# Context rows, residual rows and filter constants loaded in pieces, and a dozen small steps in other slots

## The diff under test

The context rows (ctxT) are loaded in four pieces, each with a semaphore of its own, the first before the first weights of E and the others after the loads of units 0 to 2; the first half of the residual rows (x1T) follows in two pieces after units 3 and 4, and the second half after unit 3 of F, where it was unit 1. The filter constants, five loads in a row behind the second unit of G, now go out one or two at a time up to the first unit of H. Of the modulation tiles E holds four (was six) and F six (was four); the last tile of OA and OB's seven comes one unit earlier. The scaling of the context rows goes around three slots at the end of E to F. The steps from S_LV on to S_OUT (recurrence), the second sine of the filters, the transposes, roots and means of the mix, and the neighbourhood attention move by one to four slots, and the transposes of the Fourier and Hyena outputs use two PSUM banks in turn.

```diff
--- before.py
+++ after.py
@@ -75,10 +75,10 @@
 
 for _u in range(1, 33):
     ada_tile_at(_u, -1)
-for _n in ("GB", "E"):
-    for _u in (0, 1, 2, 4, 5, 6):
+for _n, _us in (("GB", (0, 1, 2, 4, 5, 6)), ("E", (0, 1, 5, 6))):
+    for _u in _us:
         ada_tile_at(U0[_n] + _u, -2, 2048)
-for _u in range(0, 8, 2):
+for _u in range(1, 7):
     ada_tile_at(U0["F"] + _u, -2, 20480)
 for _u in range(8):
     ada_tile_at(U0["G"] + _u, -2, 24320)
@@ -91,11 +91,12 @@
     ada_tile_at(U0["IQ"] + _u, -2, 8192)
 for _u in (4, 5, 6, 7):
     ada_tile_at(U0["IQ"] + _u, -2, (21504, 20480))
-for _u in range(0, 14, 2):
+for _u in (0, 2, 4, 6, 8, 10, 11):
     ada_tile_at(U0["OA"] + _u, -2, (21504, 20480))
 for _u in range(1, 32, 2):
     ada_tile_at(U0["L"] + _u, -2, 22528)
-HOP_F, HOP_IH, HOP_J, HOP_IQ, HOP_Y = 44, 56, 63, 66, 69
+CT_OF = {_s: _k for _k, _s in enumerate([*range(START["E"] + 20, START["F"]), *range(START["F"] + 3, START["F"] + 7)])}
+HOP_F, HOP_IH, HOP_J, HOP_IQ, HOP_Y = 42, 56, 63, 66, 69
 
 
 CLOSE = [(0, 15, SH1, ADA_SLOT[15]), (16, 31, SC1, ADA_SLOT[31]), (32, 47, G1, START["F"] + 26), (48, 63, SH2, START["J"] + 8),
@@ -127,7 +128,7 @@
 TURN_AT = {(U0["IB"] + 1 + _n // 2, 2 * (_n % 2)): _n for _n in range(8)}
 TURN_AT.update({(U0["VA"] + 1 + _n // 2, 1 + 2 * (_n % 2)): 8 + _n for _n in range(4)})
 
-CONV_AT = {(U0["IH"] + 1 + _n // 2, 2 * (_n % 2)): _n for _n in range(12)}
+CONV_AT = {(U0["IH"] + 1 + _n // 2, 1 + _n % 2): _n for _n in range(12)}
 
 
 PL_AT, _k = {}, 0
@@ -137,14 +138,14 @@
     _k += _m
 
 
-S_SIG, S_F, S_LN, S_ONE, S_SCAN, S_DIST, S_QB, S_LV = 16, 17, 19, 20, 21, 29, 32, 34
-S_BEXP, S_KD, S_KDT, S_OUT = 64, 68, 74, 84
+S_SIG, S_F, S_LN, S_ONE, S_SCAN, S_DIST, S_QB, S_LV = 16, 17, 19, 20, 21, 29, 32, 35
+S_BEXP, S_KD, S_KDT, S_OUT = 65, 69, 75, 85
 S_QN = START["VA"] + 2
 S_NK, S_IX, S_TOP, S_IX1, S_TOP1, S_AT, S_Y = 92, 121, 129, 133, 141, 146, 167
 
 
 
-S_CQ, S_CT, S_CX, S_X1, S_SIN = START["E"] + 10, START["E"] + 20, START["F"] + 3, START["G"] + 6, START["G"] + 2
+S_CQ, S_CX, S_X1, S_SIN = START["E"] + 10, START["F"] + 3, START["G"] + 6, START["G"] + 2
 S_G2 = CLOSE[5][3] + 3
 S_FIL = START["IH"] + 1
 S_Z = START["IF"] + 3
@@ -152,7 +153,7 @@
 S_FD = START["J"] + 12
 S_FLIP = START["IQ"] + 9
 S_FH = START["IQ"] + 14
-NA_AT = {a: START["IQ"] + 16 + a + (4 if a >= 12 else 0) for a in range(16)}
+NA_AT = {a: START["IQ"] + 17 + a + (3 if a >= 12 else 0) for a in range(16)}
 NA_OF = {s: a for a, s in NA_AT.items()}
 S_NN = START["OA"] + 7
 
@@ -455,17 +456,23 @@
             for name, c0 in (("KA", C_KA), ("QA", C_QA), ("VA", C_VA), ("ZB", C_ZB), ("ZA", C_ZA), ("GA", C_G), ("GB", C_G + 2048)):
                 for i in range(NU[name]):
                     load(w_in, U0[name] + i, c0 + UC * i)
+
+            def load_context(g):
+                sp.dma_start(ctxT[:, 4 * g:4 * g + 4, :], A["ctxT"][:, 4 * g:4 * g + 4, :]).then_inc(S(f"x_in{g}"), 16)
+
+            sp.wait_ge(S("y_lo_set"), 4)
+            load_context(0)
             for i in range(8):
                 load(w_br, U0["E"] + i, UC * i)
-                if i == 1:
-
-                    sp.wait_ge(S("y_lo_set"), 4)
-                    sp.dma_start(ctxT, A["ctxT"]).then_inc(S("x_in0"), 16)
-                    sp.dma_start(x1T[:, 0:8, :], A["xT"][:, 0:8, META:T]).then_inc(S("xt_in"), 16)
+                if i < 3:
+                    load_context(i + 1)
+                elif i < 5:
+                    k = 4 * (i - 3)
+                    sp.dma_start(x1T[:, k:k + 4, :], A["xT"][:, k:k + 4, META:T]).then_inc(S("xt_in"), 16)
 
             for i in range(8):
                 load(w_o, U0["F"] + i, UC * i)
-                if i == 1:
+                if i == 3:
 
                     sp.wait_ge(S("ada_acc"), ada_done(HOP_F))
                     sp.dma_start(x1T[:, 8:16, :], A["xT"][:, 8:16, META:T]).then_inc(S("xt_in"), 16)
@@ -485,11 +492,16 @@
 
                     sp.wait_ge(S("pl_lo"), 32)
                     sp.wait_ge(S("ada_sum"), 1)
-                    for dst, src in ((w3[0:64, :], A["hy_w3_2"].rearrange("a k n -> (a k) n")), (kF, A["k_F"]), (kG, A["k_G"]),
-                                     (win, A["k_win"]), (bias_row[0:1, :], A["hy_bias_2"].rearrange("a b n -> a (b n)"))):
-                        sp.dma_start(dst, src).then_inc(S("fil_in"), 16)
+                    sp.dma_start(w3[0:64, :], A["hy_w3_2"].rearrange("a k n -> (a k) n")).then_inc(S("fil_in"), 16)
+                if i == 2:
+                    sp.dma_start(kF, A["k_F"]).then_inc(S("fil_in"), 16)
+                if i == 3:
+                    sp.dma_start(kG, A["k_G"]).then_inc(S("fil_in"), 16)
             for i in range(4):
                 load(w_in2, U0["H"] + i, 2048 + UC * i)
+                if i == 0:
+                    sp.dma_start(win, A["k_win"]).then_inc(S("fil_in"), 16)
+                    sp.dma_start(bias_row[0:1, :], A["hy_bias_2"].rearrange("a b n -> a (b n)")).then_inc(S("fil_in"), 16)
             for i in range(6):
                 load(w_in2, U0["IH"] + i, 3584 + UC * i)
             for i in range(2):
@@ -961,8 +973,7 @@
 
                 g = s - S_CQ
                 if 0 <= g < 4:
-                    if g == 0:
-                        act.wait_ge(S("x_in0"), 32)
+                    act.wait_ge(S(f"x_in{g}"), 32)
                     if g >= 2:
                         act.wait_ge(S("sq_add"), g - 1)
                     nc.scalar.activation(rx(sq_c[:, min(g, 1), :], 4), ctxT[:, 4 * g:4 * g + 4, :], ACT.Square).then_inc(S("x_sq"), 1)
@@ -999,7 +1010,7 @@
             def filters(s):
 
                 for i, (src, dst) in enumerate(((hid0, hid0), (hid, hid))):
-                    if s == S_SIN + 2 + 4 * i:
+                    if s == S_SIN + 2 + 8 * i:
                         act.wait_ge(S("sin_arg"), i + 1)
                         nc.scalar.activation(dst[0:64, :], src[0:64, :], ACT.Sin).then_inc(S("sin"), 1)
                 for o in range(2):
@@ -1052,8 +1063,8 @@
                     row_norm(2 + t, y2f[:, t, :], 512, t512)
                 g = s - S_FH
                 if 0 <= g < 4:
-                    pair_hi(g, 8 + 2 * g, o_hi[:, 2 * g:2 * g + 2, :], 6)
-                g = s - S_NN - 3
+                    pair_hi(g, 8 + 2 * g, o_hi[:, 2 * g:2 * g + 2, :], 6 + g % 2)
+                g = s - S_NN - 4
                 if 0 <= g < 4:
                     pair_hi(4 + g, 2 * g, f_hi[:, 2 * g:2 * g + 2, :], 4 + g % 2)
 
@@ -1129,7 +1140,7 @@
                 if c == START["L"]:
                     squares(c, 1, "OB", sqx_o, sum_o)
                 early_planes(c)
-                if c == START["L"] + 3:
+                if c == START["L"] + 4:
                     root(1, root2)
                 kt = c - S_X2 - 1
                 if 0 <= kt < 16:
@@ -1295,7 +1306,7 @@
                 p = u % 2
                 dve.wait_ge(S("mm"), C0[u + 1])
                 if i % 4 == 0:
-                    dve.wait_ge(S("xt_in"), 16 + 4 * i)
+                    dve.wait_ge(S("xt_in"), 48 if i else 32)
                 for h in range(2):
                     c = x1T[:, 2 * i + h, :]
                     m = v.tensor_tensor(c, c, ps[2 * p + h][:, 0:256], ALU.add)
@@ -1669,8 +1680,8 @@
                     dve.wait_ge(S("pl_hi"), 16 + kt + 1)
                     v.scalar_tensor_tensor(c_lo[:, kt, :], ctxT[:, kt, :], modC[:, kt:kt + 1], c_hi[:, kt, :].bitcast(F32), ALU.add, ALU.subtract)\
                         .then_inc(S("pl_lo"), 1)
-                kt = s - S_CT
-                if 0 <= kt < 16:
+                kt = CT_OF.get(s)
+                if kt is not None:
                     v.scalar_tensor_tensor(ctxT[:, kt, :], ctxT[:, kt, :], gains[:, 16 + kt:17 + kt], invc, ALU.mult, ALU.mult).then_inc(S("pl_tmp"), 1)
 
             def inverse(k, dst, src):
@@ -1705,7 +1716,7 @@
             def filters(s):
 
                 for i, d in enumerate((hid0[0:64, :], hid[0:64, :])):
-                    if s == S_SIN + 1 + 4 * i:
+                    if s == S_SIN + 1 + 8 * i:
                         n = t512[0:64, 0:256]
                         dve.wait_ge(S("mlp_in"), 16 * 6)
                         dve.wait_ge(S("fm_mm"), i + 1)
@@ -1867,7 +1878,7 @@
                 if c == START["L"] + 1:
                     sums(START["L"], 1, "OB", sqx_o, sum_o)
                 early_planes(c)
-                if c == START["L"] + 4:
+                if c == START["L"] + 5:
                     inverse(1, inv2, root2)
                 kt = c - S_X2
                 if 2 <= kt < 18:
@@ -2198,7 +2209,7 @@
                     pe.wait_ge(S("mlp_in"), 16 * 6)
                     pe.wait_ge(S("x_root"), 3)
                     mm(ps[4][0:64, 0:256], w12[0:33, 0:64], kz[0:33, 0:256], start=True, stop=True).then_inc(S("fm_mm"), 1)
-                if s == S_SIN + 4:
+                if s == S_SIN + 8:
                     pe.wait_ge(S("sin"), 1)
```

(10 more changed lines are left out.)

## The program it belongs to

```python
# first layer: projections, two branches, gates, output projection, residual
p = jnp.einsum('btnc,ncd->btnd', y, w_branch)            # stage E
g = jax.nn.sigmoid(gates.reshape(B, T, N_BRANCH, D))
merged = jnp.sum(g * p, axis=2)
h = x + merged @ w_out                                   # stage F
# second layer
mod = (silu(c) @ ada_w + ada_b)[:, None, :]              # 96 tiles of 1 MB, "ada"
mod_c = silu(c_ctx) @ ada_w + ada_b
h = modulate(rmsnorm(x, norm1_g), sh1, sc1)
hc = modulate(rmsnorm(ctx, norm1_g), csh1, csc1)         # context rows
q, k, v, f, hy = split_projection(h @ w_in)              # G, IH, IF, J, IQ
kc, vc = jnp.split(hc @ w_in[:, NA_WIDTH:3 * NA_WIDTH], 2, axis=-1)
a = neighbourhood_attention(heads(q), heads(k), heads(v), heads(kc), heads(vc), rpb)
y = merge_groups(a, fourier_mix(f),
                 hyena_mix(hy, conv_w, conv_b, hyena_kernel_spectrum(L, *filt), bias), g)
x = x + g1 * (y @ w_out)                                 # OA, OB
x = x + g2 * conv_gated_mlp(modulate(rmsnorm(x, norm2_g), sh2, sc2), *ffn)   # L, M0, M1
return rmsnorm(x, final_norm_g)
```

## The kernel as it stood

| | |
|---|---|
| median of 3 runs | 2178.07 us (2170.8 to 2178.36) |
| span of the profiled execution | 2171.5 us |
| TensorE (PE) busy | 2132.8 us, 98% |
| weight loads of TensorE (PEld) | 1987.9 us, 92% |
| VectorE (DVE) busy | 1464.8 us, 67% |
| ScalarE (ACT) busy | 1037.6 us, 48% |
| moved by DMA | 470.05 MB, mean 216 GB/s |
| chain that ended last | PE 91%, DVE 5%, ACT 2%, DMA 2%, issue 1% |

### One profiled run, no edit

One profiled execution on the slowest core, in us unless ns is written; L12 is line 12 of the kernel. 1 busy time (PEld: TensorE's weight loads), 2 busy tenths in 40 slices (PEclk: granted clock), 3 DMA queues, 4 the chain that ended last, 5 costly groups with the idle time before them and its releaser, 6 DMA issues.

```text
span 2171.5 us, 38030 instructions
## 1 busy us (share of the span) xinstructions
PE 2132.8 (98%) x16496; PEld 1987.9 (92%) x16496; DVE 1464.8 (67%) x1850; ACT 1037.6 (48%) x1418; POOL 25.0 (1%) x47
## 2 busy tenths in 40 slices
PE   7999999999999999999999999999999999999998
PEld 7989999988999999998788999999999999988886
DVE  7666556666757698696665577789666665555665
ACT  6554334444454465454433455465444444444454
POOL 0000000110000000000000000000000000000000
PEclk9999999999999999999999999999999999999999
DMA  9765655775448878786565655766777775555553
GB/s 326 239 208 195 196 194 176 232 243 162 153 156 263 295 256 267 252 285 223 182 224 166 233 175 192 255 210 229 240 245 240 243 242 195 194 193 190 182 196 112
DMA packets 339156, 470.05 MB, mean 216 GB/s; under 512 B 14797, under 2 KB 312557, under 8 KB 326126
## 3 DMA queue, kind: packets, MB, share of 16 engines
q1 hardware_dynamic: 337838, 466.93, 64.5%
q0 software_dynamic: 1152, 0.70, 0.1%
HBM read 464.80 MB, written 2.10 MB: 215 GB/s over the span
## 4 chain that ended last, share of the span: by engine, by line
PE 91%; DVE 5%; ACT 2%; DMA 2%; issue 1%; SPq 0%; ACTq 0%; DVEq 0%
PE ps L1971 64%; PE ps L1982 11%; PE ps L1990 4%; DVE wlo L1191 2%; PE ps L2002 1%; PE ps L2060 1%; ACT whi L595 1%; DMA raw<-w_branch_dram 1%; PE ps L2321 1%; PE ps L2261 1%; PE ps L2223 1%; PE ps L2255 1%; DVE arena L1257 1%; DMA raw<-w_in_dram 1%; PE ps L1926 1%
## 5 line engine op out<-in xcount | busy, mean ns | idle before, releaser
L1191 DVE TENSOR_TENSOR wlo<-raw,whi 128x1024 fp32r<-128x1024 f32 (+1 forms) x668 | 814.6, 1221 | 661.7 <-ACT whi L595 658.5
L595 ACT ACTIVATE whi<-raw 128x1024 fp32r<-128x1024 f32 (+1 forms) x668 | 706.3, 1058 | 1065.2 <-PE ps L1971 860.5
L1971 PE MATMUL ps<-f_hi,whi 128*128 128x256 f32 x2112 | 422.0, 281 | 1.6 <-DVE f_lo L1835 1.6
L1971 PE MATMUL ps<-f_lo,whi 128*128 128x256 f32 x2112 | 413.8, 277 | 0.0
L1971 PE MATMUL ps<-f_hi,wlo 128*128 128x256 f32 x2112 | 413.5, 277 | 0.0
L1971 PEld LDWEIGHTS ps<-f_hi,whi 128*128 128x128 f32 x2112 | 320.7, 188 | 14.3 <-issue 11.8
L1971 PEld LDWEIGHTS ps<-f_hi,wlo 128*128 128x128 f32 x2112 | 319.9, 188 | 0.0
L1971 PEld LDWEIGHTS ps<-f_lo,whi 128*128 128x128 f32 x2112 | 319.9, 188 | 0.0
L1971 PE MATMUL ps<-phi,whi 128*128 128x256 f32 (+2 forms) x1440 | 300.7, 290 | 0.0
L1971 PE MATMUL ps<-plo,whi 128*128 128x256 f32 (+2 forms) x1440 | 288.4, 281 | 0.0
L1971 PE MATMUL ps<-phi,wlo 128*128 128x256 f32 (+2 forms) x1440 | 288.1, 281 | 0.0
(11 more groups left out here) (380 smaller groups left out, 2595.1 us busy)
## 6 DMA issues: line engine op xcount, KB each, us to landing
raw<-w_in_dram SPq DMA_DIRECT2D x151, 1024.0 KB, 5.9
raw<-ada_w_dram SPq DMA_DIRECT2D x96, 1024.0 KB, 5.0
raw<-ffn_w_up_dram SPq DMA_DIRECT2D x88, 1024.0 KB, 5.0
raw<-ffn_w_down_dram SPq DMA_DIRECT2D x44, 1024.0 KB, 5.2
raw<-w_out_dram SPq DMA_DIRECT2D x32, 1024.0 KB, 5.7
raw<-w_branch_dram SPq DMA_DIRECT2D x16, 1024.0 KB, 6.1
arena<-xT_dram SPq DMA_DIRECT2D x4, 544.0 KB, 6.6
arena<-ctxT_dram SPq DMA_DIRECT2D x1, 2048.0 KB, 11.1
```

What stands on the lines that cost most here:

```text
L595: nc.scalar.activation(whi[slot_of(c)][:, 0:w], src, ACT.Copy).then_inc(S("split_hi"), 1)
L1191: v.tensor_tensor(wlo[slot_of(c)][:, 0:w], src, whi[slot_of(c)][:, 0:w].bitcast(F32), ALU.subtract).then_inc(S("split_lo"), 1)
L1971: l = mm(ps[2 * p + h][0:m, b:b + tt.stop - tt.start], wx[:, k], x[:, xi, tt], start=first, stop=last)
```

## A guess before measuring

The prediction took TensorE as the bound. Gains of 4, 4, 4 and 1 us made 13 us, less 1.5 us for new waits: 11.5 us, giving 2166.5 us, range 2159 to 2175.

## Measured

New time over old: 0.9894, so faster.

The kernel after takes 2151.62 us (median of 4 runs, 2148.02 to 2154.13), the kernel before 2176.59 us beside it. The ratio is 0.9894, 95% interval 0.9877 to 0.9911: 1.1% faster, about 23 us by the ratio and 25 us by the medians. The prediction was 2166.5 us with a range of 2159 to 2175: the direction was right, the size half of what came.

A forecast was written before the change was run, and what follows sets the result against it.

The forecast's parts named there:

- The bound: From 700 to 1450 us, where the change acts, TensorE bounds the kernel: busy 736.5 of 750 us.
- The stretch that was looked at: 700 to 1450 us, said to hold every moved step, with 13.5 us of TensorE idle time.
- The ceiling of 16.7 us: All the change can remove from 700 to 1450 us: 13.5 us idle plus 1.8 and 1.4 us of lowered clock.
- The late waits: Last window up to 1450 us: a 2.1 us modulation-sum wait and a 1.5 us one, with clock 4 us.
- the remaining small ones: Remaining small waits between 700 and 1450 us, counted together as a gain of 1 us.
- the 1.5 us wait: In the same last window as the modulation-sum wait; to be met by a transpose alternating between two PSUM banks.
- E: Early in E, the 2.9 us wait behind the 2 MB context load and most of its lowered clock go: 4 us.
- The middle group: The 1.6 us wait behind f_lo, the sine wait and the convolution's 1.7 us get more slots: 4 us.
- The deduction of 1.5 us for new waits: New short waits from F's six modulation tiles on VectorE and residual pieces queued among weights: 1.5 us lost.

## Looking back

### Why the time fell by twice what was forecast

The main cause is that TensorE, the bound of this kernel, no longer waits: its idle time fell by 16.6 us, and nothing that was moved made a new wait. Of the rest of the 21.8 us between the two profiled executions 1.7 us are less time at the lowered clock, 2.1 us a slower beat of the matmuls, which may not be of the change, and what is left I put down to slower first matmuls behind each wait. Four separate groups carry the gain. With the recurrence's steps put back alone the kernel took 4.2 us more, with the modulation tiles of E and F, the context scaling and the convolution 3.4 us, and with the late steps (all moved steps behind stage J) 7.6 us, each time with the group's own waits back; the kernel before with only the loads in pieces took 8.6 us less. That makes 23.8 us, against 23 to 25 measured for the whole, but these are medians of runs that did not stand side by side, good to some 3 us each, and that they add up so well is in part luck. Matched in single executions (the n-th matmul on split weights of one trace against the n-th of the other) the four are 2.2, 5.7, 7.7 and 7.7 us, 23.3 in all against 21.7.

Point by point:

- **The bound: right.** The prediction took the kernel as bound by TensorE and read the gain from its idle time. That is how the gain came: on the spot, and no other wait grew in its place.
- **The stretch that was looked at: wrong.** The prediction said that 700 to 1450 us holds every moved step. The recurrence's five slot constants act from 128 us on, and the whole-span list of PE's waits before held the line that shows it:

```profile
PE ps L2060 <- DVE arena L1453: 2.9, 1, 2.9
```

  This wait was not counted. Putting the old slots back into the new kernel brought it back and cost 4.2 us by the medians. In the profiled execution of the new kernel its removal gained 3.9 us by 140 us; 1.6 were left at 382 us, mostly because that execution stayed at half clock 3.4 us longer at about 372 us.
- **The ceiling of 16.7 us: too low for that stretch.** It was idle time (13.5) and lowered clock (3.2). Matched matmul by matmul, the stretch became 20.1 us shorter (from 1.6 ahead at the start of E to 21.7 ahead in L). Idle time there fell by 13.1 us, and the two stretches at half clock, gone, make 3.4; 2.1 more lie between 938 and 995 us, where the kernel before had a slower beat; the rest, 1.5 us, is by my estimate the slower first matmuls behind each wait. The wait on the sine measured 1.1 us idle, and the matmuls behind it came 1.7 us sooner without it.
- **The late waits: mis-sized, the largest single miss.** The prediction gave 4 us for the waits on the modulation sum and the transpose with the clock behind them, and 1 us for the remaining small ones: 5 us. Matched, this part gained 8.5 us (from 13.2 ahead at 1233 us to 21.7), and putting it back cost 7.6 us. Its five waits alone are 6.0 us and the lowered clock behind one of them 1.7, and both could be read before: of the 16.7 us that the prediction found at stake it counted only 13, and most of what it left out lies here. It also gave the 1.5 us wait the wrong remedy. That wait stood before the transposes of the attention's output, which had two PSUM banks already and now go one slot later; the two banks in turn are new for the Fourier and Hyena outputs and answer to a wait of 0.8 us.
- **E: right in mechanism, a little small.** 4 us were given for the wait behind the 2 MB context load and its clock; the matmuls around it gained 4.8 us, and as much with only the loads in pieces. (The residual rows went two or three units later, of four slots each, and not two slots.) Here are PE before, around that wait and around the 2.1 us wait for the modulation sum:

```profile
740.00:750.00 10.00, 7.08 (x48) 0.83 1.08 367
1400.00:1410.00 10.00, 7.93 (x55) 0.83 0.68 219
```

  7.08 us busy and 48 matmuls, where 10 us at the full clock hold about 88: idle time shows only 2.9 of what is lost, since a busy TensorE at 1.2 GHz counts as busy.
- **The middle group, the waits for f_lo (the low plane that F's first matmuls read), the sine and the convolution: a little small.** 4 us were given; the matmuls gained 1.4, 1.7 and 1.9 us, 5.0 in all. The sine's later slot had no part in it: with the old slot put back into the new kernel there was no wait on it and the time was 2151.1 us, so the constants in pieces were enough.
- **The deduction of 1.5 us for new waits: wrong.** There were none. It would have been right for another order: with the loads put back in their old places, the residual rows wait in the queue for a modulation tile that now lies in F, the queue stands for 18.3 us, and TensorE waits 4.4 us with the clock lowered behind it. The change moved that load two units later, and its queue had no such wait.
- **The sum.** From the 11.5 us that were forecast to the 21.7 matched in the profiled executions: 3.5 more from the late waits, 1.6 from the recurrence, 0.8 from E, 1.0 from the middle group, 1.5 from the deduction, and 2.1 from the beat (0.3 is lost between the groups).
- **The clock is a part of the size.** The profiled run before had three stretches of 3.4 us at half clock (at about 376, 745 and 1404 us), the one after a single stretch of 6.8 us (at about 372 us), beside the last 8 us of either: 1.7 us less lost. Over all runs the mean granted clock was 0.995 to 0.997 before and 0.997 to 0.998 after, about 0.0017 of the span or some 3.7 us by my estimate; that would be 2 of the 3.2 us by which the medians differ more than the two profiles. In the Trainium skill, the page "TensorE: Matmul & The Clock Gate" (Part 1) says that TensorE goes to half its clock after idleness, and that how many matmuls one kernel runs at half clock differs from run to run. The traces agree in part: the same 2.1 us wait was followed by half clock with only the loads changed and not with only the late steps put back:

```profile
1392.00:1402.00 10.00, 7.93 (x54) 0.83 0.68 222
...
```

```profile
1388.00:1398.00 10.00, 7.93 (x69) 1.00 0.68 215
```

  The first row is the kernel with only the loads in pieces, the second the kernel after with the late steps put back: the same busy time, 54 against 69 matmuls. The stretch at about 372 us agrees less well, as TensorE had no idle time in front of it. Here is PE in the kernel before and, in the second fence, in the kernel after:

```profile
374.00:384.00 10.00, 10.00 (x67) 0.83 0.33 107
```

```profile
369.00:379.00 10.00, 10.00 (x60) 0.67 0.68 227
```

  What stood there in every trace are 32 matmuls of a single column in 3.4 to 4.5 us, and in six of the eight kernels the clock fell at them or about 1 us behind. In the other two, the one with only the loads in pieces and the one with the recurrence put back, it did not; these two had a lowered clock behind the 2.9 us wait at 128 us, and the others had none there.

What stays open: why the stretch at about 372 us has the lowered clock for 6.8 us in some executions, for 3.4 in others and not at all in two, and what a single wait costs in clock beyond its idle time. The waits for the attention's heads, the transposes and the mean were put back together, not one by one, and so were the modulation tiles and the context scaling.

### What to carry to other kernels

In this kernel, where one engine is busy 98% of the span, its list of waits over the whole span was the list of what could be gained, and each line that went was gained in full where it stood, mostly with something behind it: idle time fell by 16.6 us and the span by 21.8. Add that list up before pricing; here 5 us were forecast for waits that the profile before already put at 6.0 without their clock. Match every moved constant to the stretch in which it acts before drawing the window; one group of five constants outside it was worth 2.2 us in the profiled executions and 4.2 by the medians. Price a group by matched matmuls rather than by two medians from different times, when the clock alone moves a run by 4 us (two executions of one kernel at 0.995 against two at 0.997 to 0.998). A load that waits for a semaphore in a queue of weights holds all weights behind it (18.3 us here), so when the step that it waits for moves, the load has to move as well.

### What the runs showed of the hardware

Matmuls of 256 columns on split weights mostly follow each other in one of two beats, 113.3 or 117.8 ns from start to start, at a granted clock of 1.00, and can keep one for tens of microseconds. Here are 60 us of stage F and 60 us of G and H in the kernel before:

```profile
825.00:885.00 60.00, 60.00 (x532) 1.00 0.81 267
931.00:991.00 60.00, 60.00 (x512) 1.00 0.85 282
```

And F, from 815 to 885 us, in the kernel after and in the one with the late steps put back, which have the same program up to there:

```profile
815.00:885.00 70.00, 70.00 (x617) 1.00 0.90 302
```

```profile
815.00:885.00 70.00, 70.00 (x596) 1.00 0.88 294
```

I had expected the slow beat to start where TensorE had stood idle in front of a small matmul, since it began so at 924 us in the kernel before. That theory fell. With only the loads changed, F begins with a 1.7 us wait and has the fast beat; with the late steps put back, F begins without such a wait (0.3 us) and has the slow one. In the trace of the kernel before I count 29 changes of beat between runs of at least twelve matmuls. At 27 of them other matmuls and a gap of 0.2 us or more stand in the stream, and the other two are at the starts of E and IH. Which beat follows isn't set by the program alone, since the two kernels above are the same up to there; over F it moves an execution by 2 us. So the 2.1 us between 938 and 995 us may not be of the change. Against that stands that the seven other kernels, none of which waits for the sine, all have the fast beat there.
